# DeltaNet section of a hybrid decoder layer: an own scheduled order for each engine, and value projections two heads behind instead of one

### What does this kernel compute?

```python
def gdn_mixer(qkv_raw, z, a_raw, b_raw, conv_w, a_log, dt_bias, norm_gain):
    qkv = jax.nn.silu(causal_depthwise_conv(qkv_raw.astype(f32), conv_w.astype(f32)))
    q, k, v = jnp.split(qkv, [GDN_HEADS * GDN_DK, 2 * GDN_HEADS * GDN_DK], axis=-1)
    ...
    kk = jnp.einsum('bhnid,bhnjd->bhnij', kc, kc)
    a_mat = jnp.where(causal_mask(c, strict=True), beta[..., :, None] * kk * gamma, 0.0)
    t_mat = a_mat + jnp.eye(c, dtype=f32)
    u = lax.linalg.triangular_solve(t_mat, vc * beta[..., None], ...)
    w = lax.linalg.triangular_solve(t_mat, kc * (beta * jnp.exp(cum))[..., None], ...)
    ...
    def step(state, inp):
        v_new = uu - jnp.einsum('bhck,bhkv->bhcv', ww, state)
        o = jnp.einsum('bhck,bhkv->bhcv', qd, state) + jnp.einsum('bhts,bhsv->bhtv', aq, v_new)
        state = state * dl[..., None, None] + jnp.einsum('bhsk,bhsv->bhkv', ke, v_new)
        return state, o
    _, o = lax.scan(step, s0, chunk_major(q_dec, k_end, w, u, a_qk, decay_last))
    o = rmsnorm(from_chunks(jnp.moveaxis(o, 0, 2)), norm_gain)
    return o * jax.nn.silu(z)          # then y = sum of three gated mixers, y @ w_out
```

### Which lines change?

`interleave` and its one list go. Every operation is cut into stages with an engine and a cost each, and some operations into several (`d_kk` is the TensorE half of the old `d_a`; `d_sq`, `d_query2`, `d_query3`, `g_ln`, `g_sig`, `d_last`, `d_out`, `d_gin`, `d_bst`, the block steps on GpSimd and single activations are new places). `lay_out` schedules these stages by the longest remaining path behind each, with a table of offsets by name, and gives every engine an own list. Loads go to SyncE's list by an estimated time, the six loads of the next section's weights among them. The value projection of head h stands behind the key and query projection of head h + 2, instead of h + 1. The arithmetic, tile sizes, buffers and banks stay; waits move with the operations that they belong to.

```diff
-    GROUPS = [(h, kvs) for step in range(GDN_H + 1)
-              for h, kvs in ((step, (0, 1)), (step - 1, (2,))) if 0 <= h < GDN_H]
+    GROUPS = [(h, kvs) for step in range(GDN_H + 2)
+              for h, kvs in ((step, (0, 1)), (step - 2, (2,))) if 0 <= h < GDN_H]
...
+    def mod_loads():
+        for i in range(N_MOD):
+            yield "mod_load", dict(i=i), [(DMA_, 0.9)], [("d_mod", i - MOD_SLOTS)]
...
+    def splits():
+        for i in range(1, len(ITEMS)):
+            old = [("d_proj", i - SLOTS, "item")] if i >= SLOTS else []
+            yield "d_split", dict(i=i), [(ACT_, 1.06), (POOL_, 2.46)], old
...
+    def silus(h, kvs):
+        if 0 in kvs:
+            yield "d_silu", dict(h=h, kv=0), [(ACT_, 4.1)], [("d_conv", h, 0), ("d_conv", h, 1)]
+        else:
+            yield "d_silu", dict(h=h, kv=2), [(ACT_, 3.7)], [("d_conv", h, 2)]
...
+    LAG = {PE_: 0.06, ACT_: 0.1, DVE_: 0.1, POOL_: 0.15, SP_: 0.05, DMA_: 0.1}
+    DRAIN = {PE_: 0.17, ACT_: 0.0, DVE_: 0.0, POOL_: 0.0, SP_: 2.2, DMA_: 2.2}
+    GAP = {PE_: 0.03, ACT_: 0.04, DVE_: 0.04, POOL_: 0.08, SP_: 0.05, DMA_: 0.0}
+    UNIT_LOAD = 1.8
+    STARTED = 0.0
+    SLACK = {"tail_load": 2.0, "d_kk": 0.5, "g_part": 4.0, "d_query2": 0.2, "g_exp": 0.2, "d_sq": 0.5, "d_a": 0.5,
+             "d_gin": 1.0, "d_q": 1.0, "d_proj": 0.2, "d_mod": 2.0, "d_bst": 4.0, "d_out": 0.5, "d_last": 0.5,
+             "d_store": 1.0}
+    URGENT = {"d_mod": -30.0, "g_part": -80.0, "tail_load": -60.0, "d_norm": -35.0, "d_last": 55.0, "d_proj":
+              -110.0, "d_query2": -90.0, "mod_load": -10.0, "d_gate": -220.0, "d_q": 5.0, "g_ln": -75.0, "d_gin":
...
+    def lay_out(strands):
+        tasks, ends_of = [], {}
+        for ops in strands:
+            prev = None
+            for name, a, stages, after_ in ops:
+                for m, (eng, cost) in enumerate(stages):
+                    n = len(tasks)
+                    tasks.append(dict(name=name, a=a, eng=eng, cost=cost, prev=prev, after=after_ if m == 0 else [],
+                                      part=sum(e == eng for e, _ in stages[:m])))
+                    prev = n
                 for key in keys_of(name, a):
...
+                rest[m] = t["cost"] + max([rest[b] + (0.0 if tasks[b]["eng"] == t["eng"] else
+                                                      DRAIN[t["eng"]] + LAG[tasks[b]["eng"]]) for b in behind[m]],
+                                          default=0.0)
...
+        rank = [r + URGENT.get(t["name"], 0.0) + (STARTED if t["name"] == "g_exp" or t["name"] == "g_part" and
+                                                  t["a"]["q"] + t["a"]["k0"] else 0.0) for r, t in zip(rest, tasks)]
...
+        def may_start(n):
+            t = tasks[n]
+            name, a, at = t["name"], t["a"], ready[n]
+            if name in ("d_proj", "g_part") and a["k0"] == a.get("q", 0) == 0 and len(readers) >= 2:
+                if readers[-2] not in done:
+                    return None
+                at = max(at, done[readers[-2]] + LAG[PE_])
+            if name == "d_split" and t["eng"] == ACT_ or name == "g_part" and a["k0"] == 0:
+                e = len(uses)
+                if name == "g_part" and e < 3:
+                    return None
+                if e >= RING and uses[e - RING] not in part_end:
+                    return None
+                at = max(at, (part_end[uses[e - RING]] if e >= RING else 0.0) + UNIT_LOAD + DRAIN[DMA_])
+            return at
...
+        while open_:
+            best = {}
+            for n in open_:
+                at = may_start(n)
+                if at is None:
                     continue
-                starts = a.get("k0") == 0 and a.get("q", 0) == 0
-                if starts and len(readers) >= 2 and left.get(readers[-2], 0):
-                    continue
-                weight = WEIGHT.get(name, 0)
-                begin = max([ready[n], free[stages[0][0]]] + [over.get(k, 0.0) for k in after_])
-                new_unit = name == "d_split" or (name == "g_part" and a["k0"] == 0)
-                landed = max(loads, used[-RING] if len(used) >= RING else 0.0) + UNIT_LOAD + UNIT_LATENCY
-                if new_unit and used:
-                    begin = max(begin, landed)
-                if best is None or begin + weight < best[0] - 0.01:
-                    best = (begin + weight, begin, n)
-            _, t, n = best
-            name, a, stages, _ = queue[n][at[n]]
-            at[n] += 1
-            if name == "d_proj" and a["k0"] == 0:
-                readers.append(("d_evac", a["h"], a["j"]))
-            elif name == "g_part" and a["q"] == a["k0"] == 0:
-                readers.append(("g_exp", a["g"]))
-            for m, (eng, cost) in enumerate(stages):
-                begin = max(t, free[eng])
-                if eng == PE_:
-                    if begin - free[eng] > PAUSE:
-                        slow = begin + SLOW
-                    if begin < slow:
-                        cost = min(2 * cost, cost + (slow - begin) / 2)
-                t = begin + cost
-                free[eng] = t
-                t += lag[stages[m + 1][0] if m + 1 < len(stages) else PE_]
-            if name == "d_split" or (name == "g_part" and a["k0"] == 0):
-                loads = max(loads, used[-RING] if len(used) >= RING else 0.0) + UNIT_LOAD
-                used.append(t)
-            elif name == "g_part":
-                used[-1] = t
-            if name not in ("d_proj", "d_split", "g_part"):
-                ready[n] = t + (LOAD if name in ("d_mod", "d_store") else 0)
-            for key in keys_of(name, a):
-                left[key] -= 1
-                over[key] = t
-            order.append((name, a))
-        return order
-    UNIT_LOAD, UNIT_LATENCY = 1.7, 2.9
-    PAUSE, SLOW = 1.3, 6.0
-    N_MOD = 8 * KT
-    LOAD = 4.0
-    d_plan = [("d_split", dict(i=0))] + interleave(
+                e = tasks[n]["eng"]
+                at = max(at, free[e])
+                best.setdefault(e, []).append((at, -rank[n], n))
+            e = min(best, key=lambda e: min(best[e])[0])
+            t0 = min(best[e])[0]
+            at, _, n = min((x for x in best[e] if x[0] <= t0 + WAIT[e]), key=lambda x: (x[1], x[0]))
+            t = tasks[n]
+            name, a = t["name"], t["a"]
+            end = at + t["cost"]
+            free[e] = end + GAP[e]
+            open_.discard(n)
+            order[e].append((at, name, a, t["part"]))
+            if name in ("d_proj", "g_part") and a["k0"] == a.get("q", 0) == 0:
+                readers.append(("d_evac", a["h"], a["j"]) if name == "d_proj" else ("g_exp", a["g"]))
+            if name == "d_split" and e == ACT_ or name == "g_part" and a["k0"] == 0:
+                use = ("item", a["i"]) if name == "d_split" else ("gate", a["g"], a["q"])
+                uses.append(use)
+                old = part_end[uses[-1 - RING]] if len(uses) > RING else -1.0
+                if len(uses) > 3:
+                    order[SP_].append((old, "ring_load", dict(e=len(uses) - 1), 0))
+            if name == "d_split" and e == POOL_:
+                part_end["item", a["i"]] = end
+            elif name == "g_part" and a["k0"] + G_PIECE == KT:
+                part_end["gate", a["g"], a["q"]] = end + DRAIN[PE_]
+            if e == (DVE_ if name == "g_exp" else ACT_) and name in ("d_evac", "g_exp"):
+                done[keys_of(name, a)[-1]] = end
+            for b in set(behind[n]):
+                left[b] -= 1
+                lag = 0.0 if tasks[b]["eng"] == e else DRAIN[e] + LAG[tasks[b]["eng"]] + SLACK.get(tasks[b]["name"], 0.0)
+                ready[b] = max(ready[b], end + lag)
+                if not left[b]:
+                    open_.add(b)
+        assert not any(left)
+        order[SP_] = sorted(order[SP_] + order.pop(DMA_), key=lambda x: x[0])
+        return {e: [(name, a, part) for _, name, a, part in ops] for e, ops in order.items()}, uses
+    WAIT = {PE_: 0.0, ACT_: 0.0, DVE_: 0.0, POOL_: 0.0, SP_: 0.0, DMA_: 0.0}
+    d_order, raw_events = lay_out(
         [parity(recurrence, 0), parity(recurrence, 1), parity(system, 0), parity(system, 1),
          [op for step in range(GDN_H + 1) for op in ends(step)],
          [op for h, kvs in GROUPS for op in convolution(h, kvs)],
-         [op for h, kvs in GROUPS for op in projection(h, kvs)], list(gating_units()), list(modulation())])
+         [op for h, kvs in GROUPS for op in projection(h, kvs)], list(splits()), list(gate_parts()), list(gate_ends()),
+         list(modulation()), list(mod_loads()), list(tail_loads()), [op for h, kvs in GROUPS for op in silus(h, kvs)],
+         [op for h in range(GDN_H) for op in grams(h)], [op for h in range(GDN_H) for op in inner_gates(h)]])
 
     CONV_NO = {key: n for n, key in enumerate(ITEM_NO)}
...
+        elif op == "d_kk":
+            b = part
+            pe.wait_ge(sem("d_w"), 2 * h + b + 1)
+            for c in range(4):
+                t = (4 * b + c) * P
```

(229 more changed lines are left out.)

290 lines of the change are left out of this document (123 added, 167 removed).

### What does the profiler show before the change?

One profiled execution on the slowest core, in us unless ns is written; L12 is line 12 of the kernel. 1 busy time (PEld: TensorE's weight loads), 2 busy tenths in 40 slices (PEclk: granted clock), 3 DMA queues, 4 the chain that ended last, 5 costly groups with the idle time before them and its releaser, 6 DMA issues. The chain is left out here.

```text
span 1122.9 us, 16942 instructions; the slowest of 8 cores (1100.8 to 1122.9 us)
## 1 busy us (share of the span) xinstructions
PE 1015.4 (90%) x6449; PEld 873.4 (78%) x6449; DVE 506.6 (45%) x868; ACT 446.7 (40%) x858; POOL 279.0 (25%) x374
## 2 busy tenths in 40 slices
PE   5879999999999978988889999998996978789996
PEld 2356898998989967977778888887886868568885
DVE  0372332426533334335565767575674532233333
ACT  2243434425333323445446666555654111123223
POOL 1000312223314103025304462425424000002222
PEclk9767888999999998899888999899998889889999
DMA  8941003003122325544313323132214978899960
GB/s 260 263 138 56 1 1 113 1 9 105 39 66 86 113 57 141 140 125 103 107 29 106 90 64 91 53 92 59 72 46 109 287 214 201 225 310 295 307 233 19
DMA packets 159236, 135.46 MB, mean 121 GB/s; under 512 B 27554, under 2 KB 140706, under 8 KB 158899
## 3 DMA queue, kind: packets, MB, share of 16 engines
q1 hardware_dynamic: 158644, 133.34, 41.4%
q0 software_dynamic: 512, 1.05, 0.3%
HBM read 130.70 MB, written 3.67 MB: 120 GB/s over the span
## 5 line engine op out<-in xcount | busy, mean ns | idle before, releaser
L1465 PE MATMUL bank<-hT_hi,dw_hi 128*128 128x512 f32 (+1 forms) x320 | 133.9, 418 | 20.3 <-PEq L108 7.0
L1465 PE MATMUL bank<-hT_hi,dw_lo 128*128 128x512 f32 (+1 forms) x320 | 124.3, 389 | 0.0
L1465 PE MATMUL bank<-hT_lo,dw_hi 128*128 128x512 f32 (+1 forms) x320 | 124.2, 388 | 0.0
L794 POOL TENSOR_TENSOR ht_lo<-h_rows,ht_hi 128x1024 fp32r<-128x1024 f32 x28 | 71.0, 2534 | 176.6 <-ACT ht_hi L575 176.6
L1861 POOL TENSOR_TENSOR dw_lo<-ring,dw_hi 128x1024 fp32r<-128x1024 f32 x23 | 56.9, 2473 | 200.5 <-ACT dw_hi L1597 200.4
L2088 PE MATMUL bank<-t_raw,aT 128*128 128x256 f32 x416 | 96.1, 386 | 0.0
L2088 PEld LDWEIGHTS bank<-t_raw,aT 128*128 128x128 f32 x416 | 80.1, 195 | 13.2 <-issue 2.3
L1465 PEld LDWEIGHTS bank<-hT_hi,dw_hi 128*128 128x128 f32 x320 | 65.3, 204 | 30.4 <-issue 20.5
L1477 PE MATMUL bank<-ring,own_t 128*128 128x128 f32 x640 | 81.8, 287 | 3.1 <-DMA ring<-w_in 3.1
L2249 POOL TENSOR_TENSOR tw_lo<-t_raw,tw_hi 128x1024 fp32r<-128x1024 f32 x11 | 27.3, 2478 | 226.3 <-ACT tw_hi L2157 226.3
L1477 PEld LDWEIGHTS bank<-ring,own_t 128*128 128x128 f32 x640 | 79.6, 204 | 4.2 <-DMA ring<-w_in 3.8
(11 more groups left out here) (376 smaller groups left out, 2113.8 us busy)
## 6 DMA issues: line engine op xcount, KB each, us to landing
ring<-w_in SPq DMA_DIRECT2D x64, 512.0 KB, 5.3
t_raw<-w_ffn_up SPq DMA_DIRECT2D x22, 1024.0 KB, 11.8
raw<-w_in SPq DMA_DIRECT2D x20, 1024.0 KB, 7.7
mod_raw<-ada_w SPq DMA_DIRECT2D x64, 256.0 KB, 3.1
t_raw<-w_ffn_down SPq DMA_DIRECT2D x11, 1024.0 KB, 10.1
ada_raw<-ada_w SPq DMA_DIRECT2D x8, 1024.0 KB, 18.2
t_raw<-w_out SPq DMA_DIRECT2D x4, 1024.0 KB, 9.5
h_rows<-x SPq DMA_DIRECT2D x7, 512.0 KB, 14.5
```

Of the source, the lines that this page charges most:

```text
L794: step(pool.tensor_tensor(ht[m % 2][1][:], h_rows[:, OWN - 1 - a["s"]], ht[m % 2][0][:].bitcast(F32), ALU.subtract), "ht_lo")
L1465: last = mm(banks[turn_of(n) % 2][:, 0:w], dw[i % SLOTS][wp][:, k], hT[hp][:, k, c0:c0 + w], start=(k == 0 and p == 0), stop=(k == KT - 1 ...
```

### What were the times without the change?

| what | value |
|---|---|
| time, median of 3 runs | 1130.35 us (1119.16 to 1132.41) |
| the profiled execution: its own time / span of the slowest core | 1124.64 / 1122.9 us |
| spans of the 8 cores | 1100.8 to 1122.9 us |
| TensorE busy (matmul) | 1015.4 us, 90% of the span |
| VectorE / ScalarE / GpSimd busy | 506.6 / 446.7 / 279.0 us |
| mean granted clock of TensorE, by core | 0.913 to 0.949 |
| first and last projection matmul of the section (L1465) | 423.9 and 843.9 us |

### Faster or slower?

Faster: a run takes 1.3% less time than it did.

| | before | changed |
|---|---|---|
| median, 26 runs each | 1135.39 us | 1115.63 us |
| ratio, 95% interval | 1 | 0.9872 (0.9834 to 0.9910) |
| mean span of the 8 cores, profiled execution | 1111.1 us | 1084.0 us |
| spans of the 8 cores, profiled execution | 1100.8 to 1122.9 us | 1077.5 to 1089.6 us |

The change made the kernel 1.3% faster by the ratio, 14.5 us of 1130; the prediction was 1106 us, 24 us faster. In some executions, whichever kernel runs, the granted clock of some cores is lower than that of the others (0.889 and 0.892 on two cores in the first profile of the changed kernel, 0.924 to 0.940 on the rest), so the ratios and the means of the experiments' table leave those out, while the medians hold all.

The account below looks back on a forecast made before the run. The prediction took TensorE to bound the section. From 1130 us it took 23 us for less standing and 7 us for the clock, and added 6 us for the end: 1106 us, range 1078 to 1130 us.

Parts of the forecast that it names:

- a gain over 2%: Whole kernel: the outcome of being faster by over 2%, given a chance of 0.52.
- 23 us less standing of TensorE: Section: own orders shorten TensorE's waits for other engines, so about half of its 46 us standing goes, 23 us.
- 7 us back from its clock: Section: at a clock of 0.92 about 36 us were lost; fewer stops of TensorE give back 7 us.
- 6 us lost at the section's end: Section's end: value data arrive later, the last heads' recurrences are pushed together, filler used early is missing; 6 us back.
- the later values would cover head 7's trip to the inverted blocks: Head 7: with values two heads behind, more projections stand between its keys and the end, covering that trip; wait 7.1 us.
- TensorE bounds the section, and order decides only standing and clock: From 424 to 875 us: TensorE is busy 413.45 of 451 us, no other engine near its limit.
- the other three long waits: TensorE's waits for the inverted blocks (7.1 us), a recurrence's state (7.0 us) and a gate's reader in VectorE (6.7 us).
- The way to the slower side: Lists fixed by estimated costs: engines stand while ready work waits, about 1165 us; slower by over 2% had chance 0.07.

### Why was the prediction partly wrong?

The direction was right: the kernel became faster. The time lay above the forecast, 1115.6 us for 1106 us, though within the range of 1078 to 1130 us, and a gain over 2%, given as the likeliest, did not come; the ratio was 0.987 (0.983 to 0.991). The forecast was the sum of three terms: 23 us less standing of TensorE, 7 us back from its clock, and 6 us lost at the section's end.

**The main cause of the outcome.** The change is two changes of opposite sign. With the new schedule's own order for each engine, but the value projections one head behind as before, the kernel took 0.951 (0.941 to 0.961) of the time before: 4.9% faster. Moving the values to two heads behind took 3.3 points of that back (0.984 for both, in the same session), and in the kernel before, the same move alone made it 5.2% slower (1.052, 1.045 to 1.059). The step of the prediction that failed is its sentence that the later values would cover head 7's trip to the inverted blocks, with 6 us taken back at the end. They cost some 31 us of the section (523.5 us with, 492.3 us without), five times the 6 us, and they were seen as a help to the own orders where they worked against them. That the forecast came as near as 10 us is luck in part: the gains were put at 23 + 7 = 30 us, where the new schedule with the values one head behind brought some 55 us, and the cost at 6 us, where the later values took some 37 us of it back, so the two errors nearly cancelled.

**TensorE bounds the section, and order decides only standing and clock.** This held. Over seven kernels the section's length, less what TensorE stood and less what its clock was short (the length times one less the granted clock), stayed at 433 to 444 us while the length went from 492 to 634 us. VectorE and ScalarE were busy for about the same time in each (290 to 299 and 256 to 259 us, from 424 us on). Some 4 us of the gain lie outside it: from the section's last product to the end of the kernel it took 157 us before and 152 us after. They come with the new schedule (153 us with its values one head behind, 156 us in the kernel before with only the values moved), in which the next section's loads have moved too, and the prediction had no term for them.

**Half of TensorE's standing would go, 23 us.** For the whole change it went from 54.3 to 36.4 us in the section, 18 us. The estimate had stopped at 920 us, and called 925 us the section's end; the last recurrence's output comes at 943 to 966 us, by core. It also counted among the waits that own orders could shorten 7.0 us at TensorE's queue, which lie ahead of the section's first product and stayed 7.0 us in every kernel; the other three long waits make 20.8 of its 46 us, less than half and not most. With the own orders alone 31 us went (to 22.9 us). So the term for the own orders was too small and the sum hid it. The mechanism is supported by the counterpart: when the changed kernel's engines were sorted back into one common order, TensorE stood for 108.4 us and the kernel took 1.080 of the time before. How much of the 4.9% is the own orders as such, and how much the finer stages and the priorities that came with them, no run separates. An engine takes its list in order, so whatever waits at its head holds all behind it; the Trainium skill, "PSUM — Partial Sum Buffer", section "Engine vs sequencer instructions", says that the queues of ScalarE, VectorE and GpSimd are strictly first in, first out, and the waits with the order sorted back agree (TensorE waited 17.5 us in 15 waits for one line of VectorE).

**The clock would give back 7 us.** In the whole change it took 8 us more: the loss was 37.3 us before and 45.4 us after. This term failed too, and with the same cause, for with the values one head behind the loss fell to 28.6 us, 9 us better than before. Clock and standing went together over the kernels, but not stand by stand. In the changed kernel (core 7) the clock fell after stands of 2.85 us (to 542.7 us), twice 1.3 us (to 717.2 and 719.2 us) and 2.74 us (to 759.6 us). A stand of 1.65 us (to 809.1 us) was not followed by a fall, nor were those of 1.4 to 1.5 us at 585, 597 and 686 us with the values one head behind (core 1). And the clock also fell after 580 us with no stand longer than 0.51 us in the 30 us before, and at 696 us with none at all in the 15 us before:

```profile
580.00:590.00 10.00, 8.93 (x49) 7.89 (x49) 4.09 (x9) 7.25 (x16) 7.59 (x21) 0.84 0.40 114
590.00:600.00 10.00, 10.00 (x48) 10.00 (x48) 5.71 (x15) 2.03 (x5) 6.18 (x13) 0.50 0.37 102
...
690.00:700.00 10.00, 10.00 (x71) 9.71 (x70) 4.53 (x13) 5.15 (x12) 8.51 (x20) 0.80 0.17 55
...
750.00:760.00 10.00, 7.26 (x42) 5.81 (x41) 2.11 (x4) 7.53 (x18) 2.21 (x4) 1.00 0.09 15
760.00:770.00 10.00, 10.00 (x55) 10.00 (x54) 5.52 (x6) 2.26 (x5) 1.15 (x1) 0.55 0.21 54
...
800.00:810.00 10.00, 8.35 (x75) 8.19 (x75) 5.76 (x8) 6.42 (x10) 4.32 (x5) 1.00 0.72 157
810.00:820.00 10.00, 9.18 (x74) 8.54 (x73) 3.09 (x9) 4.61 (x9) 6.49 (x23) 1.00 1.04 265
```

After 2.74 us without a matmul at 757 us the next 10 us are at 0.55, close to the lower of the two levels (1.2 of 2.4 GHz), while TensorE is busy throughout. The Trainium skill, "TensorE: Matmul & The Clock Gate", section "What's actually happening", has two states of the gate, 1.2 and 2.4 GHz, set by how busy TensorE was of late; the 0.50 of the second row agrees with the lower one, while the 0.80 of the third came although TensorE was busy by the profile for all 10 us. What set off each fall stays open.

**Filler used early is missing at the end.** This was seen rightly and is in the trace: the kernel before had 320 of its 640 gate matmuls after 905 us, the changed kernel none, and its last recurrence ran bare at 3.83 us a chunk. But it isn't what cost the expected gain, for the kernel with one head behind has an equally bare end (41 us at a clock of 0.56 after the last values, where the changed kernel has 33 us at 0.59) and is 3.3 points faster.

**How the later values cost, as far as the runs tell.** The system of equations of head h + 2 starts only once the values of head h are transposed, since they share banks and the code waits for them. In the changed kernel (core 7) the values of head 5 were transposed at 818 us and the norm of head 7, the first step of its system, came at 826 us, though its keys had been through the convolution's start at 761 us, 65 us earlier; with one head behind (core 1) these were 798, 805 and 778 us, 27 us apart. Projecting the keys first thus gained nothing and put the values later. TensorE had less that was ready in the middle, and its clock fell: from 424 us up to the last values it took 474.8 us against 437.8 us with one head behind, with 11.7 us more standing and 20.9 us more clock loss. Two heads behind in the middle alone gave that cost in full (0.988), which supports this. Two heads behind at the end alone also cost (0.977), at another place: 66 us instead of 41 us after the last values. The same link shows there: on core 5 the keys of head 7 came 9 us earlier than with one head behind (763 for 772 us), but the values of head 5 9 us later (800 for 791 us), and the norm of head 7 came 9 us later with them (807 for 798 us). What stays open is why the two don't add up, and how much of each is the order of the values themselves and how much is where the scheduler then puts the gate matmuls; no run held the one fixed while it moved the other. The link from the values to the norm was read from the code and the times of the trace and not tried by taking it away.

**The way to the slower side: fixed lists that stand while ready work waits.** It was priced at 5 us for each of eight heads, about 1165 us; from 1130 us that makes 1170 us. It didn't come for the own orders, which gained 4.9%; what cost time was the place of the values.

### What carries over to other kernels?

When a change has two parts, ask for each part what happens if it stood alone, with a price and a sign of its own; here a cost of 37 us hid inside a gain of 55 us. Where every engine walks one common list, count each wait of the bounding engine for an engine that has idle time: a new schedule with an own order for each engine was worth 4.9% in a kernel whose bounding engine was already 90% busy. Work projected earlier gains nothing if its next stage is released by something else, so before moving a load or a projection forward, look at what released the stage that uses it.

### What did the runs show of the hardware?

The clock cost about as much as the standing: in the changed kernel TensorE stood for 36.4 us of the section and lost 45.4 us to the clock, and in the slowest variant 108.4 and 93.0 us. Over the seven kernels a microsecond of standing came with 0.7 to 1.25 us of clock loss. A single stand doesn't tell what the clock will do: falls followed stands of 2.85 and 2.74 us and a pair of 1.3 us, but not four others of 1.4 to 1.65 us, and one came in a stretch without any stand (0.80 from 690 to 700 us). In the recurrence without filler TensorE was never idle for more than 0.51 us at once from 914 us on, and yet the granted clock was 0.50 from 911 to 937 us: a chain of short products with 1.45 us of pauses in each 3.83 us did not bring the clock back up.
